# Recurrent mixer: channels worked in two halves, with the decay functions moved behind the gates

**Trace summary.** The page is one execution under the profiler, slowest core; times in us unless marked ns, Lnnn a source line. Parts: engine busy times, 40 slices in busy tenths (PEclk is TensorE's granted clock), DMA queues, the critical chain, the costliest instruction groups (busy, mean ns, idle before and its releaser), DMA issues.

```text
span 2023.2 us, 37898 instructions
## 1 busy us (share of the span) xinstructions
PE 1971.1 (97%) x14623; PEld 1782.3 (88%) x14623; DVE 1110.8 (55%) x1782; ACT 892.6 (44%) x1424; POOL 234.7 (12%) x253
## 2 busy tenths in 40 slices
PE   8999999999999999999999999989999999999998
PEld 6777887777787788887899999889999999999998
DVE  6554543454433754546565555775556555675554
ACT  5444322344332653335444444654445444554443
POOL 1000110110211010201121000200001000201000
PEclk9999999999999999999999999999999999999999
DMA  8222344311234232343345555445555555445553
GB/s 319 80 66 82 137 135 147 124 54 66 89 101 167 92 99 86 115 136 104 127 157 167 185 180 165 145 144 181 187 180 191 181 185 184 160 149 175 186 179 113
DMA packets 79433, 289.30 MB, mean 143 GB/s; under 512 B 8912, under 2 KB 9168, under 8 KB 79312
## 3 DMA queue, kind: packets, MB, share of 16 engines
q1 hardware_dynamic: 77616, 281.61, 41.9%
q0 software_dynamic: 1120, 4.72, 0.8%
q10 hardware_dynamic: 576, 1.24, 0.2%
HBM read 286.49 MB, written 1.05 MB: 142 GB/s over the span
## 4 chain that ended last, share of the span: by engine, by line
PE 87%; DVE 5%; ACT 4%; issue 3%; POOL 1%; DMA 0%; DVEq 0%; POOLq 0%; ACTq 0%
PE bank L2427 26%; PE bank L2429 25%; PE bank L2428 25%; PE bank L2636 2%; PE bank L2619 2%; PE bank L2605 2%; DVE w_lo L1891 1%; ACT w_hi L1593 1%; PE bank L2533 1%; PE bank L2489 1%; PE bank L2661 1%; PE bank L2676 1%; PE bank L2573 0%; PE bank L2697 0%; PE bank L2508 0%
## 5 line engine op out<-in xcount | busy, mean ns | idle before, releaser
L2427 PE MATMUL bank<-h_hi,w_hi 128*128 128x256 f32 (+1 forms) x2720 | 866.3, 319 | 8.7 <-DVE h_lo L1986 3.4
L2429 PE MATMUL bank<-h_hi,w_lo 128*128 128x256 f32 (+1 forms) x2720 | 844.6, 311 | 0.0
L2428 PE MATMUL bank<-h_lo,w_hi 128*128 128x256 f32 (+1 forms) x2720 | 843.7, 310 | 0.0
L1891 DVE TENSOR_TENSOR w_lo<-raw,w_hi 128x1024 fp32r<-128x1024 f32 x484 | 600.8, 1245 | 384.7 <-ACT w_hi L1593 384.2
L1593 ACT ACTIVATE w_hi<-raw 128x1024 fp32r<-128x1024 f32 x484 | 508.3, 1055 | 468.3 <-PE bank L2429 417.4
L2427 PEld LDWEIGHTS bank<-h_hi,w_hi 128*128 128x128 f32 x2720 | 517.3, 190 | 60.4 <-issue 31.1
L2429 PEld LDWEIGHTS bank<-h_hi,w_lo 128*128 128x128 f32 x2720 | 517.3, 190 | 28.2
L2428 PEld LDWEIGHTS bank<-h_lo,w_hi 128*128 128x128 f32 x2720 | 518.1, 190 | 24.5 <-issue 1.9
L2427 PE MATMUL bank<-hid_hi,w_hi 128*128 128x256 f32 x704 | 198.3, 282 | 3.0 <-DVE hid_lo L2271 3.0
L2429 PE MATMUL bank<-hid_hi,w_lo 128*128 128x256 f32 x704 | 197.7, 281 | 0.0
L2428 PE MATMUL bank<-hid_lo,w_hi 128*128 128x256 f32 x704 | 197.4, 280 | 0.0
(11 more groups left out here) (235 smaller groups left out, 2130.0 us busy)
## 6 DMA issues: line engine op xcount, KB each, us to landing
raw<-in_weights SPq DMA_DIRECT2D x516, 512.0 KB, 3.4
early<-in_first SPq DMA_DIRECT2D x10, 512.0 KB, 13.7
bias<-in_rpb POOLq DMA_DIRECT2D x8, 384.0 KB, 3.4
early_o<-in_first SPq DMA_DIRECT2D x4, 512.0 KB, 16.9
x<-in_tokens SPq DMA_DIRECT2D x2, 512.0 KB, 5.4
x<-in_tokens ACTq DMA_DIRECT2D x2, 512.0 KB, 7.9
work<-in_first SPq DMA_DIRECT2D x2, 512.0 KB, 16.7
out<-cols_out SPq DMA_DIRECT2D x4, 256.0 KB, 2.1
```

Of the source, the lines that this page charges most:

```text
L1891: dve.tensor_tensor(w_lo[:, t % RAW, :], raw[:, t % RAW, :], w_hi[:, SPLIT_NO[t] % SPLIT, :].bitcast(F32), ALU.subtract).then_inc(lo_ready, 1)
L2427: nc.tensor.matmul(dst, w_hi[:, SPLIT_NO[t] % SPLIT, at], hi, start=start, stop=False, skip_group_check=shared)
L2428: nc.tensor.matmul(dst, w_hi[:, SPLIT_NO[t] % SPLIT, at], lo, start=False, stop=False, skip_group_check=shared)
L2429: return nc.tensor.matmul(dst, w_lo[:, t % RAW, at], hi, start=False, stop=stop, skip_group_check=shared)
```

**Old kernel.**

- median of three runs: 2023.73 us (2023.28 to 2025.01)
- the profiled execution's own time: 2025.01 us
- its span in the profile: 2023.2 us
- TensorE matmul busy: 1971.1 us (97%)
- DVE busy: 1110.8 us (55%)
- ScalarE busy: 892.6 us (44%)
- GpSimd busy: 234.7 us (12%)

**Task.**

```python
def rg_lru(x, w_a, b_a, w_x, b_x, lam):
    gate_a = jax.nn.sigmoid(block_diag_linear(xf, w_a.astype(f32), b_a.astype(f32)))
    gate_x = jax.nn.sigmoid(block_diag_linear(xf, w_x.astype(f32), b_x.astype(f32)))
    log_a = -LRU_C * gate_a * jax.nn.softplus(-lam.astype(f32))
    a = jnp.exp(log_a)
    mult = jnp.sqrt(-jnp.expm1(2.0 * log_a))
    bx = xf * gate_x * mult
    ...
    _, h = lax.associative_scan(combine, (a, bx), axis=1)
    return h.astype(x.dtype)

def recurrent_mixer(x, w_in, conv_w, conv_b, gate_a_w, gate_a_b, gate_x_w, gate_x_b, lam, w_out):
    y, r = jnp.split(x @ w_in, 2, axis=-1)
    y = jax.nn.gelu(y)
    r = causal_depthwise_conv(r, conv_w, conv_b)
    h = rg_lru(r, gate_a_w, gate_a_b, gate_x_w, gate_x_b, lam)
    return (y * h) @ w_out
```

**Change tried.** The `rec_r` and `rec_y` tiles are taken in two halves of four: r 0 to 3, y 0 to 3, r 4 to 7, y 4 to 7. The follow-up steps of chunk pairs 0 and 1 are placed among the products of the second half, those of pairs 2 and 3 from `rec_y` 5 to output product 2. The tanh moves out of the gate step into the decay step, next to the exp. The square of the decay keeps one pair of chunks (`a_sq`) and no longer four, so a square waits for the last reading of the square before. The delay of the gate products is 9 parts for chunks 2 and 3, and 4 parts for chunks 4 to 7, where the convolution also follows one tile earlier.

```diff
--- before.py
+++ after.py
@@ -57,7 +57,8 @@
 ADA_SLOTS = [0] * 4 + [2, 0] * 12
 
 
-REC_TILES = [(kind, n) for kind in ("rec_r", "rec_y", "rec_o") for n in range(KC)]
+REC_TILES = [(kind, 4 * half + n) for half in (0, 1) for kind in ("rec_r", "rec_y") for n in range(4)]
+REC_TILES += [("rec_o", n) for n in range(KC)]
 
 
 def tile_order():
@@ -936,40 +937,43 @@
         s.later(7, gates(1))
 
     s.later(2, first_convs)
-    for n in range(2, KC):
-        rec_r(n, 7 if n < 6 else 5, n - 1)
+    rec_r(2, 9, 1)
+    rec_r(3, 9, 2)
     rec_y(0)
-    follow_up("conv", 7)
+    follow_up("conv", 3)
     rec_y(1)
+    rec_y(2)
     follow_up("rec_decay", 0, 1)
-    rec_y(2)
+    rec_y(3)
+    follow_up("rec_rise", 0, 1)
+    rec_r(4, 4, 4)
+    follow_up("rec_root", 0, 1)
+    follow_up("rec_gelu", 0, 1)
+    rec_r(5, 4, 5)
+    follow_up("rec_bx", 0, 1)
+    rec_r(6, 4, 6)
+    follow_up("rec_scan", 0)
+    rec_r(7, 4, 7)
+    follow_up("rec_scan", 1)
+    rec_y(4)
+    follow_up("rec_scan", 2, 3)
+    follow_up("rec_out", 0)
+    rec_y(5)
+    follow_up("rec_out", 1)
     follow_up("rec_decay", 2, 3)
-    follow_up("rec_rise", 0)
-    rec_y(3)
-    follow_up("rec_rise", 1, 2)
-    follow_up("rec_root", 0, 1)
-    rec_y(4)
-    follow_up("rec_rise", 3)
+    rec_y(6)
+    follow_up("rec_rise", 2, 3)
+    rec_y(7)
     follow_up("rec_root", 2, 3)
-    follow_up("rec_bx", 0, 1)
-    rec_y(5)
-    follow_up("rec_gelu", 0, 1, 2)
-    follow_up("rec_scan", 0, 1)
-    rec_y(6)
-    follow_up("rec_out", 0)
-    follow_up("rec_scan", 2, 3)
-    follow_up("rec_bx", 2)
-    rec_y(7)
-    follow_up("rec_gelu", 3)
-    follow_up("rec_out", 1)
+    follow_up("rec_gelu", 2, 3)
+    down(0)
+    follow_up("rec_bx", 2, 3)
     follow_up("rec_scan", 4, 5)
-    follow_up("rec_bx", 3)
-    down(0)
+    down(1)
+    follow_up("rec_scan", 6, 7)
     follow_up("rec_out", 2)
-    follow_up("rec_scan", 6, 7)
-    down(1)
+    down(2)
     follow_up("rec_out", 3)
-    down(2)
     for c in range(3, KC - 2):
         down(c)
     s.split_ahead(s.tile)
@@ -1178,7 +1182,7 @@
         y_act = sb("y_act", [P, KC, SEQ], stack=mixer)
         th = sb("th", [P, KC, SEQ], stack=mixer)
         gate_w = sb("gate_w", [P, 2, KC, P], stack=mixer)
-        a_sq = sb("a_sq", [P, KC, SEQ], stack=mixer)
+        a_sq = sb("a_sq", [P, 2, SEQ], stack=mixer)
         mixer.close()
         sg_v = sb("sg_v", [P, KC, SEQ], stack=mixer)
         sg_u = sb("sg_u", [P, KC, SEQ], stack=mixer)
@@ -1267,7 +1271,6 @@
         conv_step = sem("conv_step")
         gates_ready = sem("gates_ready")
         gated_ready = sem("gated_ready")
-        tanhs = sem("tanhs")
         decays = sem("decays")
         a_squared = sem("a_squared")
         root_in = sem("root_in")
@@ -1543,9 +1546,11 @@
             def rec_decay_step(st):
 
                 p = st.c
-                pool.wait_ge(decays, 2 * p + 2)
+                pool.wait_ge(decays, 4 * p + 4)
+                if p:
+                    pool.wait_ge(root_in, p)
                 a = g_a[:, 2 * p:2 * p + 2, :]
-                pool.tensor_tensor(a_sq[:, 2 * p:2 * p + 2, :], a, a, ALU.mult).then_inc(a_squared, 1)
+                pool.tensor_tensor(a_sq[:, :, :], a, a, ALU.mult).then_inc(a_squared, 1)
 
             run = {"square": square_step, "norm_mean": norm_mean_step, "head_norm": head_norm_step, "bias": bias_step, "decay": decay_step, "ret_out": ret_out_step, 
                    "rotate": rotate_step, "merge": merge_step,
@@ -1786,11 +1791,6 @@
                     .then_inc(gates_ready, 1)
                 nc.scalar.activation(g_x[:, st.c, :], b[:, SEQ:BOTH], ACT.Sigmoid, bias=par[:, at_x:at_x + 1])\
                     .then_inc(s_free[st.s_use % 2], 1)
-                act.wait_ge(gates_ready, st.c + 1)
-                if st.c == 0:
-                    act.wait_ge(set_up_dve, 9)
-                nc.scalar.activation(th[:, st.c, :], g_a[:, st.c, :], ACT.Tanh, scale=lam[:, 0, st.c:st.c + 1])\
-                    .then_inc(tanhs, 1)
 
             def conv_step_act(st):
 
@@ -1803,10 +1803,13 @@
 
             def rec_decay_step(st):
 
-                act.wait_ge(tanhs, 2 * st.c + 2)
+                act.wait_ge(gates_ready, 2 * st.c + 2)
+                act.wait_ge(set_up_dve, 9)
                 for c in (2 * st.c, 2 * st.c + 1):
-                    nc.scalar.activation(g_a[:, c, :], g_a[:, c, :], ACT.Exp, scale=lam[:, 0, c:c + 1])\
-                        .then_inc(decays, 1)
+                    scale = lam[:, 0, c:c + 1]
+                    nc.scalar.activation(th[:, c, :], g_a[:, c, :], ACT.Tanh, scale=scale).then_inc(decays, 1)
+                    act.wait_ge(decays, 2 * c + 1)
+                    nc.scalar.activation(g_a[:, c, :], g_a[:, c, :], ACT.Exp, scale=scale).then_inc(decays, 1)
 
             def rec_root_step(st):
 
@@ -2339,7 +2342,7 @@
 
                 dve.wait_ge(a_squared, st.c + 1)
                 v = th[:, 2 * st.c:2 * st.c + 2, :]
-                dve.scalar_tensor_tensor(out=v, in0=a_sq[:, 2 * st.c:2 * st.c + 2, :], scalar=1.0, in1=v, op0=ALU.add, op1=ALU.mult)\
+                dve.scalar_tensor_tensor(out=v, in0=a_sq[:, :, :], scalar=1.0, in1=v, op0=ALU.add, op1=ALU.mult)\
                     .then_inc(root_in, 1)
 
             def rec_bx_step(st):
@@ -2353,7 +2356,7 @@
 
                 c = st.c
                 dve.wait_ge(bx_ready, c // 2 + 1)
-                dve.wait_ge(decays, c + 1)
+                dve.wait_ge(decays, 2 * c + 2)
                 dve.tensor_tensor_scan(r_conv[:, c, :], g_a[:, c, :], g_x[:, c, :], 0.0, ALU.mult, ALU.add)\
                     .then_inc(scanned, 1)
```

**Predicted.** The prediction took TensorE as the engine that ends last in the recurrent stretch. Removing 4.2 + 1.7 + 1.2 + 3.5 = 10.6 us and adding 5.7 us gave 5 us less: 2018.8 us, range 2014.0 to 2023.8.

**Outcome.** The edit cost 0.52% of the run time.

| | before | changed kernel |
|---|---|---|
| median | 2023.28 us (5 runs, 2021.15 to 2025.01) | 2033.38 us (5 runs, 2032.01 to 2035.7) |
| ratio to before | | 1.0052, 95% interval 1.004 to 1.0065 |
| span in the profile | 2023.2 us | 2032.1 us |
| recurrent stretch, from the first `r_pad` to the first `x` at its end | 1268.03 to 1345.62: 77.6 us | 1266.48 to 1352.78: 86.3 us |

The change costs 10 us by the medians. The two profiled executions differ by less, 8.9 us, and 8.7 us of that lie in the recurrent stretch, so nothing outside it needs explaining.

A forecast was written before the change was run, and what follows sets the result against it.

The forecast's parts named there:

- the 4.2 us wait before the first output product: TensorE's single wait for `mix_lo` in the recurrent stretch; all 4.2 us were to go.
- the slow clock behind it: After the 4.2 us wait, TensorE's granted clock is 0.80 for a while; the 1.7 us lost there were to go.
- the 1.2 us of waits for a bank: TensorE's waits for a bank in the recurrent stretch; most of the 1.2 us was to go.
- just in time: Output product 4's operand is finished just in time; about 1 us more wait there or at gates 6 and 7.
- gates 4 and 5 wait 1.7 and 3 us: Gate products 4 and 5 wait about 1.7 and 3 us, their convolution taps standing behind ScalarE's functions and table loads.
- 5.7 us of new waits in all: New TensorE waits at gates 4 to 7 or output product 4, by adding up operations in each engine's order: 5.7 us.
- the old 3.5 us of gate waits: Waits before the gate products for the convolution, from gates 2, 6 and 7; 3.5 us counted as removed.
- four more table loads of 1.3 us: On ScalarE each function comes twice: four more loads of 1.3 us, beside TensorE, not on its path by themselves.
- The strongest way to the other side: ScalarE's backlog delays gates 4 to 7 over 3 us each; TensorE idles some 12 us, clock falls; about 2027 us; slower: 0.09.

**Why the prediction was wrong.**

The prediction said 2018.8 us, 5 us less than before. The kernel took 2033.4 us, 10 us more.

**The main cause.** The second half of the channels reaches its output too late, because of the order of steps in the queues of ScalarE and DVE, each of which takes its steps one after the other. TensorE then stands 7.5 us before output product 4, for its operand `mix_lo`. With only the last steps of the mixer reordered and all work kept, the changed kernel took 2023.9 us, equal to the kernel before (ratio 0.9997, 0.9987 to 1.0007). That order was worth 9 to 11 us: 9.0 us by the profiled stretch, 9.5 us by the medians, 10.9 us with each kernel held against the kernel before on its own chip. The 7.5 us of waiting for `mix_lo` went, 2.5 us of waiting for `w_lo` (split weights) fell to 1.3 us, and the half clock behind them (about 1.7 us) went away. Moving only the outputs of chunk pairs 0 and 1 behind the decays (tanh and exp) of the second half gave no gain clear of noise (2032.5 us): the decays started 4.5 us earlier, but DVE's product of the gated input with the root for pair 2, on which output product 4 depends, started as late as ever, 69.5 us into the stretch. In the full reordering it started at 59.9 us. So the steps between the decays and this product matter as much; which single one carries most is not known.

**Step by step.**

- *That the 4.2 us wait before the first output product, the slow clock behind it and most of the 1.2 us of waits for a bank go.* The wait before the first output product did go: the changed kernel has no `mix_lo` wait there. So did the 1.2 us, which were for banks of `rec_y`. The slow clock had been put at 1.7 us, read from a window that began 1.1 us late; it was about 2.3 us.
- *That output product 4 gets its operand "just in time", with about 1 us for it and the last gates together.* This is the step that failed. The same kind of wait came back four output products later, and longer: 7.5 us, with 2.5 us for `w_lo` ahead of it, 10.0 us where 1 us had been allowed. The forecast added up operations in each engine's order and has no term for waits inside a queue. ScalarE waits for DVE at the outputs of pairs 0 and 1 (their product with gelu(y), which it splits for TensorE), 3.6 and 1.9 us, ahead of gate 7 and of the decays; with these outputs behind them the decays start 4.5 us earlier. And DVE's rises (the inputs of the roots) and products stand behind weight splits, which in turn wait for ScalarE's long runs: 5.0 us and 2.7 us.
- *That gates 4 and 5 wait 1.7 and 3 us, 5.7 us of new waits in all, while the old 3.5 us of gate waits go.* Gates 4, 5 and 6 waited 1.1, 0.2 and 1.1 us, and 3.4 us were for a bank of `rec_r`, which the forecast did not name. That these waits also come to 5.7 us is chance. ScalarE's run of eight tanh and exp operations held back a `w_hi`, DVE waited 4.4 us for it, and the copy that frees the bank stood behind that. With the run split in two, the bank wait went and gates 4 and 5 waited 1.8 and 3.4 us, nearly as forecast: the path through ScalarE's order was there, hidden by the wait for the bank.
- *The clock.* The prediction charged the slow clock only as something that goes away. It fell twice, to 1.2 GHz: shortly after the wait for the bank, at about 2.7 us, and with the 7.5 us wait, at about 1.7 us. The forecast's sum put nothing down for it.
- *That four more table loads of 1.3 us stay beside TensorE's path.* Eight loads in place of four, 1283 ns each. They are in queues that matter, but the kernel with the reordered last steps has all eight and equals the kernel before, so they don't force the loss. What the loads of the first half of the channels cost was not measured apart.
- *The tanh move and the single pair of squares* had no term of their own. With the old order of tiles and steps, these two cost 2.3 us (2026.6 us against 2024.2 us, ratio 1.0014, interval 1.0004 to 1.0023). With a buffer for every pair of squares the changed kernel took 2029.6 us, and the bank wait in the first half fell from 3.4 to 2.1 us, those for `w_lo` from 2.5 to 1.6 us, while the 7.5 us wait stayed.
- *The strongest way to the other side* named ScalarE's backlog at gates 4 to 7 and 2027 us. The engine was right, the place wrong: the backlog did most of its harm behind gate 7.

The sum as it came out: before, 9.3 us of waits and about 2.3 us of slow clock. After, 5.7 us of waits and 2.7 us of clock from the bank wait to gate 6, 10.0 and 1.7 us from the first output products on, and 0.4 us at the start that both have: 20.5 against 11.6 us, close to the 8.7 us by which the stretch grew. In the forecast's terms, about 11.2 us were removed (10.6 forecast) and about 20.1 us added (5.7 forecast).

The idea of two halves was not empty. With the last steps reordered and the decays of pair 1 one tile later, the kernel took 2021.6 us, 3.2 us less than the kernel before beside it (ratio 0.9984, 0.9975 to 0.9994), still less than the 5 us forecast.

On table loads, "ScalarE: Activation LUTs" of the Trainium skill, section "Table sets: the hidden batching unit", says that exp and tanh lie in one set and that tanh also comes with sigmoid. The trace agrees: eight exps between tanhs need only two loads, one for each half, and in each half the first tanh runs with no load of its own. The line of the exp in the changed kernel:

```profile
L1812 ACT ACTIVATE g_a<-g_a,lam x8: 509/510/512, 1285.8 to 1325.5; 128x256 f32<-128x256 f32 x8
L1812 ACT ACT_TABLE_LOAD  x2: 1283/1283/1283, 1284.5 to 1321.4; - x2
```

The section "What ACT_TABLE_LOAD costs" of the same page of the Trainium skill gives about 1283 ns for the load, as here, and about 1380 ns more for a drain. The trace shows no such time: the tanh ends at 1321.40, the load runs from 1321.41 to 1322.69, and the exp starts at 1322.71 us. The measurement decides; a switch costs 1.3 us here.

**What to carry to other kernels.**

When work is pulled ahead to remove a wait, give every later consumer its own deadline and add up each in-order queue up to it, with the waits *inside* the queue: a step of the early half that waits for another engine, placed ahead of the late half's chain, is paid by the late half. Put a long run of functions behind the short steps that feed the busiest engine, and the steps of the chain with the nearest deadline ahead of prefetch work that still has slack. An experiment that moves one blocking step may only move the block, as the one with the outputs of pairs 0 and 1 did; look in the trace for where it went before judging the theory.

**What the runs showed of the hardware.**

Where the clock falls, a wait costs more than its length. Behind the 7.5 us wait the granted clock was 0.50 for about 3.6 us, which cost about 1.7 us more. The length of one wait didn't settle whether it fell. With the tanh and exp of pair 1 one tile later, a wait of 1.8 us at gate 4 left the clock at 1.00, and one of 3.4 us at gate 5 was followed by matmuls that started 0.21 us apart and not 0.12 us. With the outputs of pairs 0 and 1 moved behind the decays, a wait of 1.8 us before output product 0 was followed, 1 us later, by 3.4 us at half speed. Trading the bank wait for two waits at the gates, with a fall of the clock in both cases, gained 2 us where 3 to 6 us were expected.
